# Sparse attention chunks 0 and 1 without top-k, with chunk 0's selected steps among its compressed and window steps

## What was changed

Chunks 0 and 1 (`C < ALL`, `ALL` = 2) take every causal block: no importance, top-k, `selT` or mask copies, and the compressed product is 65 columns wide. The banks, the gates and the interleaving of the first chunks change too: chunk 0's selected steps run beside its own B steps, chunk 1's B steps start once chunk 0's selected steps are all placed, and chunks 1's and 2's B steps both run beside chunk 1's selected steps. The first merge loads and matmuls are tied to chunk 0 instead of chunk 1. Semaphore counts are shifted by `ALL`. The diff, cut to its core:

```diff
+ALL = 16 * 64 // 512
+LOAD0 = 16
 ...
-    for C, gap in ((0, 3), (1, 2)):
+    for C, gap in ((0, 3), (1, 5)):
 ...
-             lambda C, i: 4 + i % 4 if C == 0 else 5 + i % 3 if C == 1 else 5)
-    A = Lane([st for C in range(NG) for st in parts[C][2]], lambda C, i: 4 + i % 2 if C == NG - 1 else 4)
+             lambda C, i: 6 + i % 2 if C == 0 else 5)
+    A = Lane([st for C in range(NG) for st in parts[C][2]], lambda C, i: 4 + i % 2 if C in (0, NG - 1) else 4)
+    beside = {C: [0] if C == 0 else [1, 2] if C == 1 else [C + 1] for C in range(NG)}
...
-            if last and key[1] == CMP and (key[2], key[3]) == (3, 1):
+            if last and key[1] == CMP and (key[2], key[3]) == (3, 1) and key[0] >= ALL:
                 info[key[0]]["top"] = at + 4
...
     def gate_a(C, n):
         i = info[C]
+        if C < ALL:
+            st = A.head()
+            for g in set(p[0] for p in st["pieces"]):
+                if opened.get((C, SEL, st["j"], g), 0) + 1 == left[(C, SEL, st["j"], g)]:
+                    if any(opened.get((C, br, st["j"], g), 0) < left[(C, br, st["j"], g)] for br in (CMP, WIN)):
+                        return False
+            return True
...
     def gate_b(C, n):
-        return C < 2 or ("end" in info[C - 2] and n >= info[C - 2]["end"] + 7)
+        if C == 1:
+            return A.head()["C"] >= 1
+        return C < 1 or ("end" in info[C - 2] and n >= info[C - 2]["end"] + 7)
...
-            nA, nB = len(parts[a["C"]][2]), len(parts[b["C"]][0]) + len(parts[b["C"]][1])
+            sel = beside[a["C"]]
+            nA, nB = len(parts[a["C"]][2]), sum(len(parts[C][0]) + len(parts[C][1]) for C in sel)
...
-            if b["C"] > a["C"] + 1:
+            if b["C"] > sel[-1]:
                 cb = False
             else:
-                q = info[b["C"]].setdefault("q", eA if b["C"] >= 2 else 0)
+                q = info[sel[0]].setdefault("q", eA if a["C"] >= 2 else 0)
...
-                a = max(a, info[1]["wslot"] + 2)
+                a = max(a, info[0]["wslot"] + 2)
...
-    selq_at = {max(info[C]["selT"] + 2, info[C]["lastwin"] + 1): C for C in range(NG)}
+    selq_at = {max(info[C]["selT"] + 2, info[C]["lastwin"] + 1): C for C in range(ALL, NG)}
...
-                if n == (info[0]["selw"] if G == 0 else info[G - 1]["mo"] + 1):
+                if n == (LOAD0 if G == 0 else info[G - 1]["mo"] + 1):
                     if G == 0:
-                        h.wait_ge(qk_pe, info[0]["e_win"])
+                        h.wait_ge(qk_pe, LOAD0 - 4)
...
-                            if (C, j, g) not in started:
+                            if C < ALL and n == info[C]["selw"]:
+                                h.wait_ge(q_ld[C % 2], 32 * (C // 2 + 1))
+                            if C >= ALL and (C, j, g) not in started:
...
-                cw = 128 if br == CMP else 65
+                cw = 128 if br == CMP and s["C"] >= ALL else 65
...
-                                    h.wait_ge(rd_v, info[1]["kwin"])
+                                    h.wait_ge(rd_v, info[0]["kwin"])
```

More of the change, by code:

```diff
@@ L1176, in nsa_steps @@
         if ca and cb:
-            nA, nB = len(parts[a["C"]][2]), len(parts[b["C"]][0]) + len(parts[b["C"]][1])
+            sel = beside[a["C"]]
+            nA, nB = len(parts[a["C"]][2]), sum(len(parts[C][0]) + len(parts[C][1]) for C in sel)
             eA = sum(1 for x in A.items[:A.i] if x["C"] == a["C"])
-            eB = sum(1 for x in B.items[:B.i] if x["C"] == b["C"])
-            if b["C"] > a["C"] + 1:
+            eB = sum(1 for x in B.items[:B.i] if x["C"] in sel)
+            if b["C"] > sel[-1]:
                 cb = False
             else:
-                q = info[b["C"]].setdefault("q", eA if b["C"] >= 2 else 0)
+                q = info[sel[0]].setdefault("q", eA if a["C"] >= 2 else 0)
                 want = (eA + 1 - q) / max(nA - q - 6, 1)
@@ L1234, in nsa_steps @@
     base = ncmp = nadd = 0
-    open_ = {}
+    shut = set()
     for n in sorted(pv_at):
@@ L1243, in nsa_steps @@
                 base += 3 if br == CMP else 2
-                ncmp += br == CMP
+                ncmp += br == CMP and C >= ALL
                 nadd += br != CMP
                 chains.append(ch)
+                shut.add(pt["key"])
                 prev[pt["bank"]] = ch["k"]
@@ L1249, in nsa_steps @@
                     info[C]["adds"] = nadd
+                    assert (C, WIN, j, g) in shut and (C, CMP, j, g) in shut
                 elif br == WIN:
@@ L1407, in gpsimd @@
                 q = wo_at.index(n)
-                h.wait_ge(qk_pe, info[1]["e_win"])
+                h.wait_ge(qk_pe, info[0]["e_win"])
                 h.dma_start(out=Wo[:, 2 * q:2 * q + 2, :], in_=c.wout_d[:, 2 * q:2 * q + 2, :]).then_inc(wo_ld, 16)
@@ L1412, in gpsimd @@
             for C in range(NG):
-                if n == info[C]["first"]:
-                    wait_pos(h, top_v, 32 * (C - 1))
-                    h.wait_ge(btab_ld[C % 2], 16 * (C // 2 + 1))
+                if C >= ALL and n == info[C]["first"]:
+                    wait_pos(h, top_v, 32 * (C - 1 - ALL))
+                    h.wait_ge(btab_ld[C % 2], 16 * (C // 2))
                     for g in range(2):
@@ L1428, in gpsimd @@
                 hh = 4 * g + j
-                if br == CMP:
+                if br == CMP and C < ALL:
+                    pass
+                elif br == CMP:
                     h.wait_ge(tmi_v, ch["ncmp"] + 1)
                     if ch["ncmp"] % 8 == 0:
-                        h.wait_ge(imp0_p, 2 * (C + 1))
+                        h.wait_ge(imp0_p, 2 * (C + 1 - ALL))
                     wait_pos(h, imp_p, ch["ncmp"])
@@ L1463, in sync @@
         for C in range(2):
-            h.dma_start(out=btab[C % 2], in_=c.btab_d[C * 512:(C + 1) * 512, :].rearrange("(a p) n -> p a n", p=128)).then_inc(btab_ld[C % 2], 16)
+            h.dma_start(out=btab[C], in_=c.btab_d[(C + ALL) * 512:(C + ALL + 1) * 512, :].rearrange("(a p) n -> p a n", p=128)).then_inc(btab_ld[C], 16)
             for g in range(2):
@@ L1499, in sync @@
                     load_wm(8 * G + 1)
-                if n == (info[0]["selw"] + 1 if G == 0 else info[G - 1]["m1"]):
+                if n == (LOAD0 + 1 if G == 0 else info[G - 1]["m1"]):
                     for t in range(4 * G, 4 * G + 3):
@@ L1503, in sync @@
             for C in range(2, NG):
-                if n == info[C - 1]["first"] + 2:
-                    h.wait_ge(imp0_p, 2 * (C - 1))
+                if C >= ALL + 2 and n == info[C - 1]["first"] + 2:
+                    h.wait_ge(imp0_p, 2 * (C - 1 - ALL))
                     h.dma_start(out=btab[C % 2], in_=c.btab_d[C * 512:(C + 1) * 512, :].rearrange("(a p) n -> p a n", p=128)).then_inc(btab_ld[C % 2], 16)
@@ L1548, in tensor @@
                 if s["kind"] == "selT":
-                    h.wait_ge(top_v, 32 * (C + 1))
+                    h.wait_ge(top_v, 32 * (C + 1 - ALL))
                     for qs in range(4):
@@ L1577, in tensor @@
                         else:
-                            if (C, j, g) not in started:
+                            if C < ALL and n == info[C]["selw"]:
+                                h.wait_ge(q_ld[C % 2], 32 * (C // 2 + 1))
+                            if C >= ALL and (C, j, g) not in started:
                                 started.add((C, j, g))
-                                h.wait_ge(selq_v, 8 * C + 2 * j + g + 1)
+                                h.wait_ge(selq_v, 8 * (C - ALL) + 2 * j + g + 1)
                             ins = h.matmul(out, KE[:, g, kt * 128:(kt + 1) * 128], Q[:, g, j, q0:q0 + w], start=begin, stop=True, skip_group_check=True)
@@ L1601, in tensor @@
                         continue
-                    V = vco[:, g, kt, :] if br == CMP else va[:, kt, (2 if br == WIN else 0) + g, 0:65]
+                    V = vco[:, g, kt, 0:cw] if br == CMP else va[:, kt, (2 if br == WIN else 0) + g, 0:65]
                     for i in range(w // 128):
@@ L1697, in readout @@
             r = rz[ch["k"] % 2]
-            cw = 128 if br == CMP else 65
+            cw = 128 if br == CMP and C >= ALL else 65
             Ov = bk(ch["bank"])[:, 0:4 * cw].rearrange("p (a b) -> p a b", a=4)
@@ L1712, in readout @@
             if br == CMP:
-                wait_pos(h, imp_p, ch["ncmp"] - 1)
-                h.tensor_tensor(out=tmi[ch["ncmp"] % 2][:, :, 1:64], in0=Ov[:, :, 65:128], in1=r[:, 0:4].unsqueeze(2).broadcast_to([128, 4, 63]),
-                                op=ALU.mult).then_inc(tmi_v, 1)
+                if C >= ALL:
+                    wait_pos(h, imp_p, ch["ncmp"] - 1)
+                    h.tensor_tensor(out=tmi[ch["ncmp"] % 2][:, :, 1:64], in0=Ov[:, :, 65:128], in1=r[:, 0:4].unsqueeze(2).broadcast_to([128, 4, 63]),
+                                    op=ALU.mult).then_inc(tmi_v, 1)
                 dst = acc[C % 2][:, :, hh * 64:(hh + 1) * 64]
@@ L1746, in vector @@
                 elif s["kind"] == "selT":
-                    wait_pos(h, selq_v, 8 * s["C"])
```

(7 more changed lines are left out.)

## What the kernel has to compute

```python
SEQ, SEL_LEN, SEL_TOPK, WINDOW, NSA_Q_BLOCK = 4096, 64, 16, 512, 64
pc = softmax(where(cm, q @ kc * scale, NEG_INF)) * cm              # compressed keys
o_c = pc @ vc
imp = einsum('bqgc,cn->bqgn', pc.sum(axis=3), overlap)             # importance of each of 64 blocks
imp = where(forced, FORCE_SCORE, imp)                              # block 0, own block, the one before
imp = where(blk_ids <= qblk, imp, NEG_INF)                         # causal
_, idx = lax.top_k(imp, 16)                                        # 16 blocks of 64 keys
ss = where(key_pos <= qpos, q @ ks[idx] * scale, NEG_INF)
o_s = softmax(ss) @ vs[idx]
o_w = softmax(where(window mask, q @ kw * scale, NEG_INF)) @ vw
y_b = g0 * o_c + g1 * o_s + g2 * o_w
```

## Where the time went without the edit

| | |
|---|---|
| time, median of 3 runs | 2977.2 us (2976.26 to 3013.08) |
| the profiled execution | 2977.41 us |
| its span on the slowest core | 2975.9 us (cores 2967.4 to 2975.9) |
| granted TensorE clock, cores | 0.986 to 0.989 |
| busy: PE | 2797.8 us (94%) |
| busy: PEld | 1579.3 us (53%) |
| busy: DVE | 1287.6 us (43%) |
| busy: ACT | 1649.8 us (55%) |
| busy: POOL | 517.0 us (17%) |

### Its profile

How to read it: one execution, slowest core, us unless ns; L and a number is a source line. 1 busy time by engine, 2 the same in 40 slices (tenths; PEclk the granted TensorE clock), 3 DMA queues, 4 the chain that set the end, 5 groups by cost and what they waited for, 6 DMA issues and landing times.

```text
span 2975.9 us, 63106 instructions; the slowest of 8 cores (2967.4 to 2975.9 us)
## 1 busy us (share of the span) xinstructions
PE 2797.8 (94%) x24262; PEld 1579.3 (53%) x24262; DVE 1287.6 (43%) x3300; ACT 1649.8 (55%) x2130; POOL 517.0 (17%) x750
## 2 busy tenths in 40 slices
PE   5998999999997899999999999979999999999997
PEld 3556666666555555555555565534444444444443
DVE  5763444445985565545343423233222222222222
ACT  4558999998665666778788899931010010110110
POOL 4661111112223221212111111000000000000000
PEclk9999999999998999999999999999999999999998
DMA  6424334132223343635332223256354353353441
GB/s 164 147 91 74 74 69 76 31 48 60 80 72 102 74 141 98 171 115 122 111 95 97 79 83 97 90 170 203 137 177 142 128 184 134 135 183 122 141 155 57
DMA packets 96291, 336.92 MB, mean 113 GB/s; under 512 B 16673, under 2 KB 27170, under 8 KB 90786
## 3 DMA queue, kind: packets, MB, share of 16 engines
q1 hardware_dynamic: 81682, 276.96, 28.5%
q0 software_dynamic: 14320, 55.94, 9.7%
HBM read 313.29 MB, written 82.31 MB: 133 GB/s over the span
## 4 chain that ended last, share of the span: by engine, by line
PE 75%; ACT 10%; issue 7%; DVE 6%; DMA 2%; POOL 0%; DVEq 0%; ACTq 0%; SPq 0%; POOLq 0%
PE pair L1895 21%; PE pair L1907 10%; ACT arena L578 8%; PE pair L1623 7%; PE pair L1581 6%; PE pair L1605 5%; PE pair L849 5%; PE pair L457 4%; PE pair L1652 3%; PE pair L1633 3%; PE pair L519 2%; PE pair L1576 2%; ACT arena L1688 1%; PE pair L487 1%; PE pair L1583 1%
## 5 line engine op out<-in xcount | busy, mean ns | idle before, releaser
L1688 ACT ACTIVATE arena<-pair 128x1024 bf16<-128x1024 f32 (+2 forms) x744 | 737.6, 1006 | 210.3 <-PE pair L1583 104.9
L1895 PE MATMUL pair<-arena 128*128 128x512 bf16 x2816 | 611.5, 380 | 0.0
L1914 ACT ACTIVATE arena<-pair 128x512 f32<-128x512 f32 x176 | 105.1, 597 | 769.3 <-PE pair L1895 769.3
L578 ACT ACTIVATE arena<-pair 128x1024 bf16<-128x1024 f32 (+1 forms) x544 | 488.2, 1121 | 9.0 <-PE pair L487 8.9
L1895 PEld LDWEIGHTS pair<-arena 128*128 128x128 bf16 x2816 | 276.1, 98 | 333.9 <-issue 3.3
L1605 PEld LDWEIGHTS pair<-arena 128*128 128x128 bf16 x5808 | 270.0, 98 | 135.9 <-issue 31.0
L1581 PE MATMUL pair<-arena 128*128 128x512 bf16 (+3 forms) x1152 | 318.0, 362 | 13.1 <-ACT arena L1688 12.0
L1605 PE MATMUL pair<-arena 128*128 128x65 bf16 (+1 forms) x5808 | 304.4, 196 | 24.2 <-DVE arena L1722 23.0
L1929 DVE TENSOR_TENSOR arena<-arena,pair 128x512 bf16<-128x512 f32 x176 | 121.0, 688 | 466.9 <-ACT arena L1914 466.9
L1907 PE MATMUL pair<-arena 128*128 128x512 bf16 x1408 | 305.2, 379 | 0.0
L519 PE MATMUL pair<-arena 128*128 128x129 bf16 x4224 | 291.9, 220 | 12.2 <-DVE arena L678 7.0
(11 more groups left out here) (186 smaller groups left out, 2957.9 us busy)
## 6 DMA issues: line engine op xcount, KB each, us to landing
arena<-wgu_s SPq DMA_DIRECT2D x176, 512.0 KB, 4.6
arena<-wm_s SPq DMA_DIRECT2D x64, 768.0 KB, 4.7
arena<-x SPq DMA_DIRECT2D x64, 512.0 KB, 7.0
arena<-xTn_s SPq DMA_DIRECT2D x16, 1024.0 KB, 7.1
h_s<-arena SPq DMA_DIRECT2D x32, 512.0 KB, 3.9
arena<-h_s SPq DMA_DIRECT2D x32, 512.0 KB, 5.6
y<-arena POOLq DMA_DIRECT2D x32, 512.0 KB, 3.0
wgu_s<-w_gu POOLq DMA_DIRECT2D x22, 512.0 KB, 5.9
```

The lines of the kernel that those rows point to most:

```text
L578: h.activation(out=pbuf[n % NP].rearrange("p (s q) -> p s q", s=2)[:, :, 0:w], in_=src.rearrange("p (s q) -> p s q", s=2)[:, :, 0:w], func ...
L1688: h.activation(out=dst, in_=src, func=AF.Exp, scale=0.125)._wait_ge(qk_pe, s["e"] + 1).then_inc(ex_a, 1)
L1895: ins = h.matmul(bk(4 + 2 * (j % 2) + i), wr[J % 4][:, i, k, :], hT[G % 2][:, :, k, :], start=k == 0, stop=k == 7, skip_group_check=True)
```

## Forecast, written ahead of the run

The prediction took TensorE's idle time and low clock at the sparse attention opening as what could be won: 10 us idle, 4 of clock, 2 of work, summed as 16 to 18; 2977 - 17 = 2960 us, range 2946 to 2973.

## On the chip

Faster: a run takes 0.9% less time than it did.

The changed kernel takes 2950.9 us (median of 4 runs) against 2976.8 us before: a ratio of 0.991 with a 95% interval of 0.9894 to 0.9926, 26 us faster. The prediction was 2960 us, with a range of 2946 to 2973 us. In some executions of every kernel the cores of one die have a lower granted clock and the time is longer; without these the medians are 2950.6 us for the changed kernel and 2976.4 us for the one before, and the runs further down are told by such medians (for the kernel with the late merge also without a run of 2984 us, in which two cores had a clock of 0.98).

The account below looks back on a forecast made before the run.

Parts of the forecast that it names:

- the opening of the stage: Sparse attention stage, 920 to 1010 us: TensorE idle 24.3 of 90 us, mean clock 0.79 in 40 us; the change acts here.
- nothing changes behind it: From 1010 us, under the merge matmuls, TensorE is full with the same work; chunks 3 to 7 are scheduled as before.
- few banks: Opening of the stage: VectorE readouts through few banks are one idle source; TensorE's value product waited 15.0 us, 6 times.
- a second, separate wait of the selected steps for the pick: Opening of the stage: the other idle source, chunk 0's top-k and mask copies, before which no selected step can start.
- the new stretch without merge matmuls: Chunk 0's 28 steps: 35 us against about 24 of TensorE work, plus 3, 14 us idle; idle time falls 10 us.
- 4 of 5 us of low clock: Opening of the stage: the low clock cost 24.7 x 0.21 = 5 us, of which 4 were expected back.
- the narrower product and the missing transposes: TensorE work: the narrower compressed product and the dropped transposes save 2 us.
- The way to the other side: Chunk 1's 16 compressed and window readouts through one bank: 16 waits of 2.5 us cost 40 against 17 won, 3000 us.

## Review

### Why the time fell, and why it was forecast too small

The kernel became 26 us faster, 2976.8 to 2950.9 us, mainly because the pick's work (the top-k units of chunks 0 and 1 and the copies that write their masks) left VectorE's queue in the first 70 us of the sparse attention stage. TensorE had waited 15.0 us there for VectorE to read out finished banks, with gaps of up to 6.1 us, and from 950 to 990 us ran at a mean granted clock of 0.79. In the changed kernel the same waits come to 0.4 us and the clock there is 1.00. Two runs show it from both sides. With the pick gone but the order, the banks and the merge of before kept, the kernel took 2954.7 us and TensorE waited 0.2 us for readouts. With the new order kept and only the work of the 16 top-k units and 16 mask copies put back on scratch data that nobody needs, it took 2968.3 us and waited 12.5 us. All reordering together is worth the remaining 4 us; the earlier merge matmuls account for nearly all of them (3.6 us are lost when these begin at slot 64 instead of 36), and placing chunk 0's selected steps among its others for none (2950.2 us without).

The prediction forecast 17 us less, 2960 us with a range of 2946 to 2973 us, and the time came within that range. In part this was luck. The prediction blamed the banks for the readout waits, and its sum did not hang on that cause, since it took the idle time of the new stretch from a pace of exps and readouts; that pace was too slow in its turn. Point by point:

- That the opening of the stage, 24.3 us idle and a low clock, was what could be won, and that nothing changes behind it: right in the main. The stage is 27.9 us shorter on core 7 (the slowest one before the change), 18.1 us of it idle time, the idle time behind the first merge matmul is 46 us in both kernels, and the steps from chunk 3 on keep their order.
- That the readout waits came from "few banks", beside a second, separate wait of the selected steps for the pick: wrong, and the step with the most in it. With the very same banks and slots and no pick the waits were 0.2 us. The rows showed a wait of TensorE for a VectorE instruction; what VectorE did just before that instruction was not read, and in the longest gap it was the pick: 1.4 us a unit, with three units inside the 6.1 us, behind 2.9 us for eight copies. TensorE's own waits for the rest of the pick were small: 1.3 us for the copy behind the first transpose and 0.3 us for the mask copies.
- That the new stretch without merge matmuls leaves 14 us idle (28 steps in 35 us, set by 24 readouts at 1.3 us, against about 24 us of TensorE work, and 3 us more until the merge comes in): the mis-sized term. The 36 slots up to the first merge matmul took 37.1 us, at which pace 28 steps take 29 us; TensorE was busy for 32.1 of the 37.1 us and idle for 5.0. The readouts did not set the pace: VectorE was busy for 22.4 us, ScalarE's exps for 31.2. So the idle time of the opening fell by 18 us (23.2 to 5.0), where the forecast had 10; that is most of what it fell short by. The 1.3 us of a readout had been read between two compressed readouts of the kernel before, with their importance product.
- That 4 of 5 us of low clock come back: the right size, a little low. On the core that was compared the clock went from 0.90 to 1.00 over 62.6 us of busy time, some 6 us (an estimate).
- That the narrower product and the missing transposes save 2 us of TensorE work: not separated. Busy time fell by 9.8 us, 6 of which are the clock; up to 4 are left for this.
- The way to the other side, chunk 1's readouts through one bank at 2.5 us a wait, 40 us: it did not come. From 920 to 1110 us TensorE waited 1.2 us for readouts in all. The 2.5 us were a price of the pick's work: with it gone, the old banks and the new ones both show next to no such wait.

The Trainium skill ("TensorE: Matmul & The Clock Gate", section "A second HAM failure mode: psum-queue depth-cycling") tells of a kernel in which TensorE idled briefly but often between groups of matmuls, so that its clock swung between two levels, and puts lost throughput down to the throttling. These traces agree that such idling can cost clock beside its own time: with the work put back, 17.1 us of idle time came with a clock of 0.83 over 40 us. Brief idling alone did not do it: without the pick, in the old order, 9.9 us of idle time with 0.2 us of readout waits left the clock at 1.00.

What stays open: the work put back cost 17.7 us in the new order, and the pick's removal won 22 us in the old one. What else went with the pick (the importance products and additions, the compressed product at 128 columns, the two groups of transposes and the selected steps' wait) may account for the other 4 us, or the order may; none of these was tried alone.

### What to carry to other kernels

When TensorE waits for a small readout, read the timeline of the engine that makes it for the time just before: a readout of 0.4 us can be late because of side work that is queued ahead of it, and then another order of matmuls does little (here 8 us of 26 while the work stayed; more banks with the work in place were not tried). Cut such work if you can. Moving it under filler matmuls in TensorE's own queue does not hide the wait, since they stand behind it: here that cut the loss by about half, 7.9 us instead of 17.7. Where removing work also allows a new order, measure the two apart; here the order brought 4 us of 26.

### What the runs showed of the hardware

- The number of readout waits alone did not set the granted clock. With 8 of them, 12.5 us in all and the longest 4.7 us, the mean clock from 950 to 990 us was 0.83; with 8, 6.5 us in all and the longest 2.3 us, it was 1.00 there and, on six of the eight cores, in the 20 us after. On the other two it was 0.91 in those 20 us, and the 20 value products behind the longest wait took 1.26 us instead of 0.76, though that wait was the same 2.3 us. So the length of a wait alone does not decide either, and these runs do not separate it from the sum of the waits or the busy time around them.
- Before the change, with gaps of 4.1 and 6.1 us, the mean clock from 950 to 990 us was 0.79: between the levels of 2.4 GHz and 1.2 GHz, with both in the stretch. The windows view gives 0.50 from 955 to 960 us and 1.00 from 965 to 975 us.
- A top-k unit over 64 values a partition (MAX8, MATCH_REPLACE8, MAX8, a comparison) is four short instructions of 0.21 to 0.26 us that wait for each other, with a load of 0.09 us ahead of the second, 1.4 us in all.
